# Delta rule on one core: the next unit prepared in six parts, one to each level, over one PSUM bank instead of two

## The chip, the cores and the metric

The kernel runs on one core of one Trainium2 chip. The metric is the device time of one execution in microseconds, as the median of several runs. Engines are named as in the profile: PE (TensorE matmul), PEld (its weight load), DVE (VectorE), ACT (ScalarE), POOL (GpSimd), SP (SyncE). Each engine executes its own list of instructions in order; between engines only semaphores order the work.

## The reference, cut to what matters

The program is two trunk layers of a diffusion backbone for 128 context and 256 latent tokens. Each layer has three token mixers, a merge and an expert layer. The change touches the last step of mixer C, the gated delta rule, with eight heads of width 128, forward and backward:

```python
def gdn_scan(q, k, v, g, beta, s0):
    ...
    decay = jnp.exp(jnp.where(incl, g[..., :, None] - g[..., None, :], -jnp.inf))
    kb = k * beta[..., None]
    a = jnp.where(strict, jnp.einsum('bhnid,bhnjd->bhnij', kb, k) * decay, 0.0)
    t = lax.linalg.triangular_solve(a + eye, ...)          # inverse of a unit triangular matrix
    u = t @ (v * beta[..., None])
    qk = jnp.einsum('bhnid,bhnjd->bhnij', q, k) * decay
    ...
    def step(s, xs):
        u_new = u_c - w_c @ s
        o = qg_c @ s + qk_c @ u_new
        s = s * gl_c + jnp.swapaxes(kd_c, -1, -2) @ u_new
        return s, o
```

So every block of tokens needs two matrices before anything else: the key gram times decay times beta (which is inverted) and the query gram times decay (which multiplies `u_new` at the end).

## The kernel before, in words

The stage `stage_gdn` runs once in each of the two layers. It goes through six units (`GUNITS`), each one tile of 128 tokens in one direction: units 0 and 1 are the context tile forward and backward, units 2 to 5 the two latent tiles. The eight heads of a unit are handled as two groups of four (`hg` 0 and 1), which are interleaved.

A unit inverts its triangular matrix by seven levels (`LEVELS`, n = 0 to 6), doubling the block size each time. Level 0: POOL multiplies the matrix by the level's mask (L1410), PE transposes it (L1473), DVE subtracts it from the identity (L1618) and copies the rows that the next level changes (L1597). Levels 1 to 5: POOL masks the halves it needs (L1407), PE makes the first product (L1445 and L1448), ACT copies it out of PSUM (L1546), PE makes the second product (L1458), DVE subtracts it (L1625) and copies rows for the next level. Level 6 (`LAST`) works with full matrices: `four` on PE (L1437), ACT copies (L1548, L1552), DVE L1633. Then comes the tail: DVE prepares right-hand sides (L1647 to L1651) and u (L1654), PE makes the outputs and the state update (L1437, L1519), DVE adds the outputs (L1663 or L1665, and in latent units L1667 and L1668) and updates the state (L1671, L1672). At the end of a group's tail DVE raises the signal `tail` (L1677), for which POOL waits before level 0 of the next unit.

While a unit is in its levels, the matrices of the next unit v + 1 are prepared in the same lists. A preparation of one group has these steps: POOL writes the masked log decays (`scaled_mask`, L1389, four operations of 128x128); PE sums them down the rows into PSUM bank 6 (`sums`, L1421); DVE subtracts and clips (`exponents`, L1578); ACT takes the exponential (`exps`, L1530); PE makes the key gram in bank 6 and the query gram in bank 7 (`grams`, L1429 and L1431, shown as eight matmul instructions each); DVE multiplies decay by the triangle, the key gram by decay, the query gram by decay, and the key matrix by beta (`pairs`, L1588 to L1591). The last of these raises `pair`. `sums` of one group waits for `pair` of the group before, since bank 6 is read until then.

The order of this work among the levels is written out by hand. For group 0 the mask is made after level 1, sums and exponents after level 1, grams and exponentials after level 2, the pairs after level 3. For group 1 mask, sums and exponents come after level 4, grams and exponentials after level 5, and the pairs in the tail, between u (L1654) and the output sums. Unit 0 is prepared in a prologue, and unit 5 prepares nothing. The buffers of a unit's matrices (`MTS`, `QDS`) are double: unit v uses the pair v % 2.

Of the kernel before, what the change touches and what calls it, by code (L numbers as in the profile page):

```python
# [11 lines left out]
ALU = mybir.AluOpType  # L12
# [5 lines left out]
P = 128  # L18
# [117 lines left out]
def bc(ap, n):  # L136

    return ap.unsqueeze(1).to_broadcast([ap.shape[0], n, ap.shape[1]])
# [7 lines left out]
def build(nc, I, O, debug=None):  # L146
    ctx = ExitStack()
    with ctx:
# [1177 lines left out]
        def stage_gdn(l):  # L1326
# [3 lines left out]
                        " turned tcopy ks r un u out kd snew state supd stored tail")  # L1330
# [42 lines left out]
            with nc.Block(no_gpsimd_drain=True) as block:  # L1373
# [9 lines left out]
                def _(pool):  # L1383
# [9 lines left out]
                    scaled_mask(0, 1)  # L1393
                    for v, (t, d) in enumerate(GUNITS):
                        for n in range(LEVELS):
# [16 lines left out]
                            if v + 1 < U and n in (1, 4):  # L1412
                                scaled_mask(v + 1, int(n == 4))

                @block.tensor
                def _(pe):
# [7 lines left out]
                    def grams(v, hg):  # L1424
                        ts_ = slice(GUNITS[v][0] * P, (GUNITS[v][0] + 1) * P)
                        pe.wait_ge(s["dec"], ug(v, hg))
                        for h in range(4):
                            k = KQT[:, 8 + hg * 4 + h, ts_]
                            nc.tensor.matmul(PS[6][:, h * P:(h + 1) * P], k, k, start=True, stop=True)  # L1429
                        for h in range(4):  # L1430
                            mm = nc.tensor.matmul(PS[7][:, h * P:(h + 1) * P], KQT[:, 8 + hg * 4 + h, ts_],  # L1431
                                                  KQT[:, hg * 4 + h, ts_], start=True, stop=True)
                        mm.then_inc(s["gram"], 1)
# [29 lines left out]
                    for hg in range(2):  # L1463
                        sums(0, hg)
                        grams(0, hg)
                    for v, (t, d) in enumerate(GUNITS):
                        ts_ = slice(t * P, (t + 1) * P)
                        for n in range(LEVELS):
# [26 lines left out]
                            if v + 1 < U:  # L1495
                                if n in (1, 4):
                                    sums(v + 1, int(n == 4))
                                if n in (2, 5):
                                    grams(v + 1, int(n == 5))
# [26 lines left out]
                def _(act):  # L1526
# [14 lines left out]
                    for v, (t, d) in enumerate(GUNITS):  # L1541
                        for n in range(1, LEVELS):
# [10 lines left out]
                            if v + 1 < U and n in (2, 5):  # L1553
                                exps(v + 1, int(n == 5))
# [13 lines left out]
                def _(dve):  # L1568
# [13 lines left out]
                    def pairs(v, hg):  # L1582
                        t, d = GUNITS[v]
                        incl = bc(TRI[:, TRI_LO if d else TRI_UP, :], 4)
                        q, m = QDS[v % 2][hg], MTS[v % 2][hg]
                        dve.wait_ge(s["expd"], ug(v, hg))
                        dve.wait_ge(s["gram"], ug(v, hg))
                        c.link(nc.vector.tensor_tensor(q, q, incl, ALU.mult))  # L1588
                        c.link(nc.vector.tensor_tensor(m, q, bank(6), ALU.mult))
                        c.mark(nc.vector.tensor_tensor(q, q, bank(7), ALU.mult))  # L1590
                        nc.vector.tensor_tensor(m, m, bl(BTA[:, t, d * 8 + hg * 4:d * 8 + hg * 4 + 4], P), ALU.mult)\  # L1591
                            .then_inc(s["pair"], 1)
# [15 lines left out]
                    for hg in range(2):  # L1608
                        exponents(0, hg)
                        pairs(0, hg)  # L1610
                    for v, (t, d) in enumerate(GUNITS):
                        gss = [slice(d * 8 + hg * 4, d * 8 + hg * 4 + 4) for hg in range(2)]
                        for n in range(LEVELS):
# [42 lines left out]
                        if v + 1 < U:  # L1656
                            pairs(v + 1, 1)
# [852 lines left out]
```

## Time and profile before

| what | value |
|---|---|
| time, median of 3 runs | 4593.12 us (4587.8 to 4601.29) |
| profiled execution, span from first to last instruction | 4596.4 us (no other time of it is given) |
| busy: PE, PEld | 3932.0 us (86%), 3268.9 us (71%) |
| busy: DVE, POOL, ACT | 2728.6 us (59%), 1695.7 us (37%), 1550.2 us (34%) |
| the stage of the change, first pass | 821.4 to 1111 us, 289.6 us, mean granted clock 0.82 |
| the stage of the change, second pass | 3108 to 3399 us, 291.0 us, mean granted clock 0.82 |

The profile is of one execution, the times are of others, so a sum made from the profile is compared with its span first. The clock column of a stretch is the TensorE clock that was granted, as a share of full speed: 1.00 stands for 2.4 GHz, 0.50 for 1.2 GHz. In a timeline, neighbouring instructions of one line are merged into one row with a count; the bracket at its end tells how long the engine was idle before it and what released it.

### The profile page before, as it was taken

How to read it: one execution, taken by the hardware profiler on the slowest of the kernel's cores; microseconds unless marked ns; L12 is line 12 of the kernel's file. 1: busy time of each engine (PE TensorE's matmuls, PEld its weight loads, DVE VectorE, ACT ScalarE, POOL GpSimd, SP SyncE). 2: the span in 40 equal slices, each digit the busy share in tenths (PEclk: the TensorE clock that was granted, in tenths of full speed). 3: DMA queues.
4: the chain of work that ended last, by engine and by line, in shares of the span. 5: the costliest groups of instructions: out<-in, count | busy, mean ns of one | idle time of the engine just before them, and what ended most of it. 6: DMA issues, size and time to landing. Idle time of an engine off the chain costs nothing. (4 is left out here: it accounts for less than half of the span.)

```text
span 4596.4 us, 61719 instructions
## 1 busy us (share of the span) xinstructions
PE 3932.0 (86%) x20616; PEld 3268.9 (71%) x20616; DVE 2728.6 (59%) x5840; ACT 1550.2 (34%) x3206; POOL 1695.7 (37%) x1392
## 2 busy tenths in 40 slices
PE   5788798788789979999867887877887999799998
PEld 3567587666688868888645765876666888688876
DVE  3212556564368976669833135564643798766798
ACT  2334433222331282224323344332223313722243
POOL 2245253343333303335332542533433343033353
PEclk8899898888899999999978999987888999999999
DMA  5333331001338829999753333310013297399997
GB/s 200 120 120 112 111 112 65 5 6 54 107 106 312 311 109 350 356 360 367 284 186 114 131 114 117 110 47 8 3 56 122 99 337 277 130 360 350 360 369 274
DMA packets 335082, 819.48 MB, mean 178 GB/s; under 512 B 29548, under 2 KB 109500, under 8 KB 332732
## 3 DMA queue, kind: packets, MB, share of 16 engines
q1 hardware_dynamic: 258772, 530.74, 32.7%
q0 software_dynamic: 73728, 268.47, 15.6%
q10 hardware_dynamic: 2304, 16.78, 0.9%
q8 instruction: 148, 2.42, 0.2%
q14 instruction: 130, 1.06, 0.1%
HBM read 791.15 MB, written 24.74 MB: 178 GB/s over the span
## 5 line engine op out<-in xcount | busy, mean ns | idle before, releaser
L294 POOL TENSOR_TENSOR weight_ring_low<-weight_ring,weights_high 128x512 fp32r<-128x512 f32 x608 | 803.4, 1327 | 1233.5 <-ACT weights_high L265 1233.0
L2102 PE MATMUL bank<-work,weight_ring 128*128 128x256 f32 x4096 | 905.1, 379 | 1.6 <-ACT gates_z L2202 1.6
L2102 PEld LDWEIGHTS bank<-work,weight_ring 128*128 128x128 f32 x4096 | 777.1, 190 | 111.3 <-issue 1.9
L265 ACT ACTIVATE weights_high<-weight_ring 128x512 fp32r<-128x512 f32 x608 | 378.8, 631 | 831.8 <-PE bank L319 311.9
L2118 PE MATMUL bank<-expert_low,expert_gates_split 128*128 128x512 f32 x1024 | 401.0, 392 | 0.0
L318 PE MATMUL bank<-weights_high,h_features_high 128*128 128x512 f32 x672 | 267.7, 398 | 31.9 <-POOL weight_ring_low L294 18.6
L319 PE MATMUL bank<-weights_high,h_features_low 128*128 128x512 f32 x672 | 264.3, 393 | 0.0
L322 PE MATMUL bank<-weight_ring_low,h_features_high 128*128 128x512 f32 x672 | 264.3, 393 | 0.0
L2374 DVE TENSOR_TENSOR expert_gates_split<-work,expert_gates_split 128x256 fp32r<-128x256 f32 x256 | 108.8, 425 | 244.0 <-ACT expert_gates_split L2188 239.7
L2180 ACT ACTIVATE expert_high<-weight_ring 128x1024 fp32r<-128x1024 f32 x128 | 134.5, 1053 | 341.0 <-DMA weight_ring<-in_peer_v_dram 322.7
L335 PE MATMUL bank<-h_features_high,weights_high 128*128 128x384 f32 x640 | 220.2, 344 | 20.2 <-POOL weight_ring_low L294 10.2
L2117 PE MATMUL bank<-expert_high,expert_gates_split 128*128 128x512 f32 x512 | 216.1, 422 | 19.9 <-DVE expert_low L2368 15.2
L2118 PEld LDWEIGHTS bank<-expert_low,expert_gates_split 128*128 128x128 f32 x1024 | 193.6, 189 | 36.0
L2117 PE MATMUL bank<-h_features_high,expert_gates_split 128*128 128x512 f32 x512 | 214.1, 418 | 4.7 <-DVE expert_gates_split L2374 4.7
L336 PE MATMUL bank<-h_features_low,weights_high 128*128 128x384 f32 x640 | 217.7, 340 | 0.0
L339 PE MATMUL bank<-h_features_high,weight_ring_low 128*128 128x384 f32 x640 | 217.5, 340 | 0.0
L2180 ACT ACTIVATE h_features_high<-weight_ring 128x1024 fp32r<-128x1024 f32 x128 | 134.6, 1052 | 229.3 <-DMA weight_ring<-in_peer_v_dram 227.5
L2171 ACT ACTIVATE work<-bank 128x512 f32<-128x512 f32 x128 | 75.3, 589 | 389.7 <-PE bank L2102 389.7
L2119 PE MATMUL bank<-expert_high,expert_gates_split 128*128 128x512 f32 x512 | 201.3, 393 | 0.0
L2119 PE MATMUL bank<-h_features_high,expert_gates_split 128*128 128x512 f32 x512 | 200.0, 391 | 0.0
L1194 DVE SCALAR_TENSOR_TENSOR work<-bank,work 128x125 f32<-128x125 f32 (+2 forms) x576 | 188.0, 409 | 0.0
L318 PEld LDWEIGHTS bank<-weights_high,h_features_high 128*128 128x128 f32 x672 | 128.1, 191 | 69.4 <-POOL weight_ring_low L294 35.0
(417 smaller groups left out, 8628.3 us busy)
## 6 DMA issues: line engine op xcount, KB each, us to landing
weight_ring<-in_peer_u_columns_dram SPq DMA_DIRECT2D x256, 512.0 KB, 6.1
weight_ring<-in_peer_v_dram SPq DMA_DIRECT2D x256, 512.0 KB, 5.5
weight_ring<-in_w_in_dram SPq DMA_DIRECT2D x208, 512.0 KB, 5.3
weight_ring<-in_w_mod_dram SPq DMA_DIRECT2D x32, 1024.0 KB, 5.3
weight_ring<-in_w_branch_dram SPq DMA_DIRECT2D x48, 512.0 KB, 6.9
weight_ring<-in_w_mod_dram SPq DMA_DIRECT2D x32, 512.0 KB, 6.2
weight_ring<-in_peer_wq_dram SPq DMA_DIRECT2D x32, 512.0 KB, 5.5
merged<-gate_matrix_rest SPq DMA_DIRECT2D x32, 512.0 KB, 8.8
```

Of the source, the lines that this page charges most:

```text
L265: nc.scalar.activation(WH[:, k % HIGHS, :], RW[:, j, k, :], ACT.Copy).then_inc(s["high"], 1)
L294: ops.tensor_tensor(RWL[:, j, k, :], RW[:, j, k, :], WH[:, k % HIGHS, :].bitcast(F32), ALU.subtract)\
L318: nc.tensor.matmul(PS[3 * j + t], xh[:, k, rows], WH[:, k % HIGHS, :], start=(k == 0), stop=False)
L319: mm = nc.tensor.matmul(PS[3 * j + t], xl[:, k, rows], WH[:, k % HIGHS, :], start=False, stop=False)
L322: mm = nc.tensor.matmul(PS[3 * j + t], xh[:, k, rows], RWL[:, j, k, :], start=False, stop=(k == KT - 1))
L335: nc.tensor.matmul(out, WH[:, k % HIGHS, cols], HTH[:, k, :], start=(k == 0), stop=False)
L336: mm = nc.tensor.matmul(out, WH[:, k % HIGHS, cols], HTL[:, k, :], start=False, stop=False)
L2102: mm = nc.tensor.matmul(PS[4 + p % 2][:, b * DENSE:(b + 1) * DENSE], UR[:, q % RB, k * P:(k + 1) * P], HTF[:, k, :], start=(k == 0), stop= ...
L2117: nc.tensor.matmul(out, wh, hi[:, cs], start=(n == 0), stop=False)
L2118: nc.tensor.matmul(out, wh, lo[:, cs], start=False, stop=False)
L2119: mm = nc.tensor.matmul(out, wl, hi[:, cs], start=False, stop=(n == N_KEYS - 1))
L2180: nc.scalar.activation(VHI[n % 4], UR[:, q % RB, :], ACT.Copy).then_inc(s["v_high"], 1)
```

## The change

PE's `grams` becomes two functions, `key_grams` and `query_grams`, and DVE's `pairs` becomes `key_pairs` and `query_pairs`. Both grams now go through bank 6, one after the other; bank 7 is left out of the preparation. Two signals are new: `gram_keys` (the key gram is in bank 6) and `pair_keys` (it has been read, and the bank may take the query gram). Each level now carries one part of the preparation, for group 0 in levels 0 to 2 and for group 1 in levels 3 to 5: sums and exponents after levels 0 and 3, key grams, exponentials and key pairs after 1 and 4, query grams and query pairs after 2 and 5. The mask of group 1 is made after level 1, and that of group 0 of unit v + 2 behind the last level of unit v. In the tail no preparation is left.

```diff
@@ POOL
                     scaled_mask(0, 1)
+                    scaled_mask(1, 0)
...
-                            if v + 1 < U and n in (1, 4):
-                                scaled_mask(v + 1, int(n == 4))
+                            if v + 1 < U and n == 1:
+                                scaled_mask(v + 1, 1)
+                        if v + 2 < U:
+                            pool.wait_ge(s["lv"], lev(v, LAST, 0))
+                            scaled_mask(v + 2, 0)
@@ PE
-                    def grams(v, hg):
+                    def key_grams(v, hg):
                         pe.wait_ge(s["dec"], ug(v, hg))
                         for h in range(4):
                             k = KQT[:, 8 + hg * 4 + h, ts_]
-                            nc.tensor.matmul(PS[6][:, h * P:(h + 1) * P], k, k, start=True, stop=True)
+                            mm = nc.tensor.matmul(PS[6][:, h * P:(h + 1) * P], k, k, start=True, stop=True)
+                        mm.then_inc(s["gram_keys"], 1)
+
+                    def query_grams(v, hg):
+                        pe.wait_ge(s["pair_keys"], ug(v, hg))
                         for h in range(4):
-                            mm = nc.tensor.matmul(PS[7][:, h * P:(h + 1) * P], KQT[:, 8 + hg * 4 + h, ts_],
+                            mm = nc.tensor.matmul(PS[6][:, h * P:(h + 1) * P], KQT[:, 8 + hg * 4 + h, ts_],
                                                   KQT[:, hg * 4 + h, ts_], start=True, stop=True)
                         mm.then_inc(s["gram"], 1)
...
                             if v + 1 < U:
+                                if n in (0, 3):
+                                    sums(v + 1, n // 3)
                                 if n in (1, 4):
-                                    sums(v + 1, int(n == 4))
+                                    key_grams(v + 1, n // 3)
                                 if n in (2, 5):
-                                    grams(v + 1, int(n == 5))
+                                    query_grams(v + 1, n // 3)
@@ ACT
-                            if v + 1 < U and n in (2, 5):
-                                exps(v + 1, int(n == 5))
+                            if v + 1 < U and n in (1, 4):
+                                exps(v + 1, n // 3)
@@ DVE
+                    def key_pairs(v, hg):
                         dve.wait_ge(s["expd"], ug(v, hg))
+                        c.link(nc.vector.tensor_tensor(q, q, incl, ALU.mult))
+                        dve.wait_ge(s["gram_keys"], ug(v, hg))
+                        nc.vector.tensor_tensor(m, q, bank(6), ALU.mult).then_inc(s["pair_keys"], 1)
+
+                    def query_pairs(v, hg):
                         dve.wait_ge(s["gram"], ug(v, hg))
-                        c.link(nc.vector.tensor_tensor(q, q, incl, ALU.mult))
-                        c.link(nc.vector.tensor_tensor(m, q, bank(6), ALU.mult))
-                        c.mark(nc.vector.tensor_tensor(q, q, bank(7), ALU.mult))
+                        c.mark(nc.vector.tensor_tensor(q, q, bank(6), ALU.mult))
+                        dve.wait_ge(s["pair_keys"], ug(v, hg))
                         nc.vector.tensor_tensor(m, m, bl(BTA[...], P), ALU.mult).then_inc(s["pair"], 1)
...
                             if v + 1 < U:
+                                if n in (0, 3):
+                                    exponents(v + 1, n // 3)
                                 if n in (1, 4):
-                                    exponents(v + 1, int(n == 4))
-                                if n == 3:
-                                    pairs(v + 1, 0)
+                                    key_pairs(v + 1, n // 3)
+                                if n in (2, 5):
+                                    query_pairs(v + 1, n // 3)
...
-                        if v + 1 < U:
-                            pairs(v + 1, 1)
```

## Rows read from the trace of the kernel before

**Rows 1.** Stretch table of the first pass; columns: stretch, length, busy per engine, clock.

```profile
821.40:1111.00 289.60, 239.35 (x2000) 194.31 (x2000) 169.12 (x405) 60.47 (x137) 108.26 (x132) 0.82 0.02 5
```

**Rows 2.** Groups by line, first pass, DVE and POOL; busy, mean, idle before.

```profile
L1625 DVE TENSOR_TENSOR weight_ring<-weight_ring,bank 128x128 f32<-128x128 f32 x120 | 28.8, 281 | 55.6 <-PE bank L1458 55.4
...
L1410 POOL TENSOR_TENSOR weight_ring<-weight_ring,layer_tables 128x512 f32<-128x512 f32 x24 | 30.1, 1268 | 116.7 <-DVEq L1677 91.1 <-DVE weight_ring L1591 15.8 <-PE bank L1448 9.8
```

**Rows 3.** Timeline of unit 1, PE and DVE; start, length, engine, line, count, idle.

```profile
889.22 1.32 PE L1458 MATMUL bank<-weight_ring 64*128 64x64 f32 x16
...
893.00 1.32 PE L1458 MATMUL bank<-weight_ring 64*128 64x64 f32 x16
...
897.59 1.32 PE L1458 MATMUL bank<-weight_ring 64*128 64x64 f32 x16
...
900.83 1.32 PE L1458 MATMUL bank<-weight_ring 64*128 64x64 f32 x16
...
901.89 0.85 DVE L1591 TENSOR_TENSOR weight_ring<-weight_ring,small 128x512 f32<-128x512 f32 x1
...
902.88 1.10 PE L1421 MATMUL bank<-weight_ring,triangles 128*128 128x512 f32 x2 [0.73 <-DVE weight_ring L1591]
...
905.26 1.32 PE L1458 MATMUL bank<-weight_ring 64*128 64x64 f32 x16
...
906.63 0.49 DVE L1625 TENSOR_TENSOR weight_ring<-weight_ring,bank 128x128 f32<-128x128 f32 x2 [0.17 <-PE bank L1458]
...
907.51 1.06 PE L1431 MATMUL bank<-work 128*128 128x128 f32 x8
...
908.40 1.95 PE L1437 MATMUL bank<-weight_ring 128*128 128x128 f32 x16
```

**Rows 4.** Timeline of the tails of units 0 and 2, ACT, POOL, DVE, PE.

```profile
883.61 0.60 ACT L1562 ACTIVATE work<-bank 128x512 f32<-128x512 f32 x1 [1.19 <-PE bank L1437]
...
883.97 2.49 POOL L1410 TENSOR_TENSOR weight_ring<-weight_ring,layer_tables 128x512 f32<-128x512 f32 x2 [13.96 <-DVEq L1677]
...
959.26 1.49 DVE L1654 TENSOR_TENSOR weight_ring<-bank,small 128x512 f32<-128x512 f32 x2
...
961.00 1.06 PE L1519 MATMUL bank<-gdn_states,work 128*128 128x128 f32 x8
...
963.31 0.68 DVE L1663 COPY h_tokens<-bank 128x512 f32<-128x512 f32 x1
```

**Rows 5.** Timeline of unit 3's first levels, PE.

```profile
972.56 0.64 PE L1445 MATMUL bank<-triangles,weight_ring 128*128 128x128 f32 x2
...
973.99 0.66 PE L1445 MATMUL bank<-triangles,weight_ring 128*128 128x128 f32 x2 [0.17 <-DVE weight_ring L1597]
...
975.21 1.97 PE L1458 MATMUL bank<-weight_ring 64*128 64x64 f32 x16
977.11 2.07 PE L1421 MATMUL bank<-weight_ring,triangles 128*128 128x512 f32 x2
978.98 0.64 PE L1445 MATMUL bank<-triangles,weight_ring 128*128 128x128 f32 x2
...
981.42 1.32 PE L1458 MATMUL bank<-weight_ring 64*128 64x64 f32 x16
```

**Rows 6.** Stretch table of four stretches at half clock, both layers; columns as in rows 1.

```profile
844.80:858.40 13.60, 13.54 (x89) 10.00 (x88) 5.44 (x18) 2.48 (x5) 6.45 (x10) 0.50 0.00 1
...
967.80:981.30 13.50, 10.59 (x66) 7.09 (x66) 7.68 (x18) 1.47 (x3) 7.73 (x11) 0.50 0.00 1
...
1063.30:1097.40 34.10, 30.22 (x215) 24.08 (x216) 14.10 (x45) 11.01 (x32) 11.28 (x13) 0.50 0.00 0
...
3309.30:3319.40 10.10, 8.71 (x54) 5.86 (x54) 5.26 (x14) 1.23 (x3) 6.79 (x10) 0.50 0.01 3
```

**Rows 7.** Timeline of the prologue, PE and DVE.

```profile
827.08 2.07 PE L1429 MATMUL bank<-work 128*128 128x128 f32 x8 [1.22 <-DVE weight_ring L1578]
...
833.02 0.68 DVE L1591 TENSOR_TENSOR weight_ring<-weight_ring,small 128x512 f32<-128x512 f32 x1
```

More of the change, by code:

```diff
@@ L1329, in stage_gdn @@
             s = signals("chain squares mean root mg gb dec gram pair expd lv xdone xcopy ydone updated"
-                        " turned tcopy ks r un u out kd snew state supd stored tail")
+                        " turned tcopy ks r un u out kd snew state supd stored tail gram_keys pair_keys")
             BUF = RING.rearrange("p (b h n) -> p b h n", b=16, h=4)
@@ L1428, in grams @@
                             k = KQT[:, 8 + hg * 4 + h, ts_]
-                            nc.tensor.matmul(PS[6][:, h * P:(h + 1) * P], k, k, start=True, stop=True)
+                            mm = nc.tensor.matmul(PS[6][:, h * P:(h + 1) * P], k, k, start=True, stop=True)
+                        mm.then_inc(s["gram_keys"], 1)
+                    def query_grams(v, hg):
+                        ts_ = slice(GUNITS[v][0] * P, (GUNITS[v][0] + 1) * P)
+                        pe.wait_ge(s["pair_keys"], ug(v, hg))
                         for h in range(4):
-                            mm = nc.tensor.matmul(PS[7][:, h * P:(h + 1) * P], KQT[:, 8 + hg * 4 + h, ts_],
+                            mm = nc.tensor.matmul(PS[6][:, h * P:(h + 1) * P], KQT[:, 8 + hg * 4 + h, ts_],
                                                   KQT[:, hg * 4 + h, ts_], start=True, stop=True)
@@ L1464, in _ @@
                         sums(0, hg)
-                        grams(0, hg)
+                        key_grams(0, hg)
+                        query_grams(0, hg)
                     for v, (t, d) in enumerate(GUNITS):
@@ L1580, in exponents @@
                         ins.then_inc(s["dec"], 1)
-                    def pairs(v, hg):
-                        t, d = GUNITS[v]
-                        incl = bc(TRI[:, TRI_LO if d else TRI_UP, :], 4)
+                    def key_pairs(v, hg):
+                        incl = bc(TRI[:, TRI_LO if GUNITS[v][1] else TRI_UP, :], 4)
                         q, m = QDS[v % 2][hg], MTS[v % 2][hg]
                         dve.wait_ge(s["expd"], ug(v, hg))
+                        c.link(nc.vector.tensor_tensor(q, q, incl, ALU.mult))
+                        dve.wait_ge(s["gram_keys"], ug(v, hg))
+                        nc.vector.tensor_tensor(m, q, bank(6), ALU.mult).then_inc(s["pair_keys"], 1)
+                    def query_pairs(v, hg):
+                        t, d = GUNITS[v]
+                        q, m = QDS[v % 2][hg], MTS[v % 2][hg]
                         dve.wait_ge(s["gram"], ug(v, hg))
-                        c.link(nc.vector.tensor_tensor(q, q, incl, ALU.mult))
-                        c.link(nc.vector.tensor_tensor(m, q, bank(6), ALU.mult))
-                        c.mark(nc.vector.tensor_tensor(q, q, bank(7), ALU.mult))
+                        c.mark(nc.vector.tensor_tensor(q, q, bank(6), ALU.mult))
+                        dve.wait_ge(s["pair_keys"], ug(v, hg))
                         nc.vector.tensor_tensor(m, m, bl(BTA[:, t, d * 8 + hg * 4:d * 8 + hg * 4 + 4], P), ALU.mult)\
@@ L1609, in _ @@
                         exponents(0, hg)
-                        pairs(0, hg)
+                        key_pairs(0, hg)
+                        query_pairs(0, hg)
                     for v, (t, d) in enumerate(GUNITS):
```

## The prediction, made before the changed kernel was run

> **What bounds the kernel now.** I read the busy shares and the forty slices of the page first, then the stretches of the two passes through the delta-rule stage, then that stage's groups of instructions by line, and at last its timeline unit by unit. The change touches only this stage, which runs once in each of the two layers for about 290 us [rows 1], together some 580 of the 4596.4 us span. In it TensorE (PE) is marked busy 239 of 290 us, VectorE (DVE) 169, GpSimd (POOL) 108, ScalarE (ACT) 60, DMA next to nothing. No engine is full; what the reader is to see is a loop of waits. DVE's L1625, which ends every level, sat idle 55.6 us for PE's second product L1458, and POOL's L1410, which begins a unit, sat idle 91.1 us for DVE's last signal of the unit before [rows 2]. So time is set by (a) the chain of one level, first product, ACT copy, second product, DVE update, and (b) the chain between units, DVE's tail, POOL's mask product, transposes. Work for the next unit costs only where it is in front of these on an in-order engine.
>
> Three facts of the chain carry the sum. At full clock, starts of L1458 lie 3.78 us apart when one sums product stands between, 4.59 with the sixteen gram matmuls, 3.24 with nothing of PE's, 4.43 with sums that first waited 0.73 us for DVE's pairs, and 3.14 from the last L1458 to the final level with grams between [rows 3]. At half clock a level with sums takes 6.21 us (975.21 to 981.42) [rows 5]. And the granted clock is half in the first levels of most units: four rows stand for ten such stretches: unit 0's (13.6 us), unit 3's (13.5 us), that of the second layer's unit 4 (10.1 us), and unit 5's, which prepares nothing and stayed at half for 34.1 us [rows 6].
>
> **The change part by part.** Matmuls, DVE operations, exponentials and masks are the same in number. Ten preparations (five units, two layers) are cut differently, so I cost positions.
>
> *PE in the levels.* The sixteen gram matmuls that followed levels 2 and 5 become eight after levels 1 and 2 and eight after 4 and 5; one sums product moves from level 1 to level 0, the other from 4 to 3. A step with eight gram matmuls should equal one with sums: the sums stand 1.10 us on PE (L1421), eight grams 1.06 (L1431), and part of either lies in PE's wait for DVE. Sums cost a step 3.78 - 3.24 = 0.54 us, sixteen grams 4.59 - 3.24 = 1.35; eight lie between a quarter of that step's growth and half, 0.34 and 0.68, and I take the sums' 0.54, so 3.78 for each. Level 2 to the final level is now 4.59 + 3.24 + 4.43 + 3.14 = 15.40 us. After: three steps of 3.78, and a last one where PE is free after eight matmuls, at about 907.5, while DVE's last update ends at 906.63 + 0.49 = 907.12 [rows 3]; the final level then begins near 907.4 instead of 908.40, so 2.14. Sum 13.48, gain 1.92 a unit. Seven units (1 to 4, without the second layer's unit 1) have that; the other three, at half clock until level 3, gain about 1.4 (two steps of 3.78 and one of 2.14 for 10.81, and a little in the step at half). 7 x 1.92 + 3 x 1.4 = 17.6. The 0.73 us wait for L1591 is in this; it goes since group 0's pairs now end a level before the next sums. Next late there is PE itself, then the DVE update.
>
> *DVE in the levels.* Each level gets two operations of 0.69 us or one set of exponents of 1.13. Counted from the end of a level's second product at full clock, DVE's updates and copies take 0.9 us, the sums or grams are done at 1.1, so the two operations end at 2.3 to 2.6; the next L1625 is due at 3.1 (3.78, less the 1.32 of the product, plus half of it for group 0). Cost nothing, cover 0.5 us. Without it, every 0.1 us late in all six slots costs 6 us over ten preparations. Waiting in DVE's list behind the new wait for the key grams is exactly that L1625, and PE's next level behind it. ACT's exponentials stand a level earlier behind its copies; ACT is busy 60 of 290 us [rows 1]. POOL's mask of group 0 moves from level 1 of the unit to the final level of the unit before, where POOL then has only its long wait for DVE [rows 2]; one mask, not two, remains among the levels. Nothing taken for either.
>
> *The tail.* Four pair operations stood between DVE's u and the output sums. In a latent unit u ends at 959.26 + 1.49 = 960.75, PE's first output is done at 961.00 + 1.06 = 962.06, and DVE begins only at 963.31 [rows 4]. Without the pairs it begins near 962.15: 1.15 us, not the 2.8 us of the four operations. In a context unit ACT's second state copy, done at 883.61 + 0.60 = 884.21, becomes the bound of group 1: POOL's second product starts near 884.55 instead of 885.2 (883.97 + 2.49 - 1.27), 0.65 us. Per layer 3 x 1.15 + 2 x 0.65 = 4.75, together 9.5 us.
>
> *Sums after level 0.* Here PE had no slack: group 0's next level begins at 972.56, before the transposes' row is over. At half clock the sums step is 978.98 - 977.11 = 1.87 us, and 0.17 of it fills the wait at 973.99 [rows 5]: 1.70 us lost. At full clock half of 1.87 less the wait for DVE: 0.5 (bounds 0 and 0.94). Eight units at half, two at full: 14.6 us lost.
>
> *The clock.* In five of the eight preparing units with a half stretch (units 2 to 4 of the first layer, 3 and 4 of the second) it ended within 3 us after the first sums, as in unit 3, sums to 979.18 and half to 981.3 [rows 5, 6]; in the other three after the grams, as in unit 0 at 858.4. The sums now come 977.11 - 972.56 = 4.55 us earlier. If the rise follows them, 4.55 us at half become 4.55 x 3.78 / 6.21 = 2.77: 1.78 us saved a unit, 8.9 in five. Bounds: at worst the rise comes a whole level later than now in all eight, 8 x (6.21 - 3.78) = 19.4 lost; at best all eight rise earlier and the two stretches behind context units go altogether, each at least 10.1 x (1 - 3.78 / 6.21) = 3.9, 8 x 1.78 + 7.8 = 22. I take 8.9: in those five the rise came behind the sums, and in unit 5, which has none, it stayed away.
>
> *Prologue.* Grams and pairs were 827.08 to 833.70 [rows 7]. In series: key grams to 829.0, product 829.8, query grams to 831.7, two operations to 833.2. Gain 0.45, four times; the clock, full for the second sums now, may take it back (1.5). I take 1.
>
> *A rule against it.* The trace shows PE waiting for DVE on bank 6 only once a unit, 0.73 us [rows 3]. The Trainium skill, "PSUM — Partial Sum Buffer", section "Summary: rules for kernel authors", says to aim matmuls at a different bank from the one being read and to guard by bank. By that, one bank would make PE stand still for DVE's reading, as in the prologue, 0.8 us at each of twenty changes, 16 us and a sum of 6 instead of 22. I don't take it: a whole level lies between the key product's reading and the query grams.
>
> **Sum.** 17.6 + 9.5 - 14.6 + 8.9 + 1.0 = 22.4 us. Against the profiled execution, 4596.4 us from first to last instruction (no other time of it is shown), 4574.0. The median of the three runs, 4593.12, lies 3.3 below, so the forecast is 4570.7, said as 4571.
>
> **Rivals.**
> 1. *The clock gives nothing*: half stretches end at the same instants as now. For it: three units needed the grams, which are halved. Against: five did not. Gain 22.4 - 8.9 = 13.5, 4580. This is on the edge of 0.3% (13.8 us), which is about what a measurement of this kernel can tell from no change.
> 2. *The clock gives more*: the context falls go and all eight stretches shorten. For it: the gap shrinks, and every level has a dense part. Against: the tails of the latent units stay the longest gaps of PE, and lose only 1.15 us. 22.4 - 8.9 + 22 = 35.5, 4558.
> 3. *Slower: the half clock stays.* The one dense block of sixteen is gone; if eight don't raise the clock, a unit runs at half like unit 5 [rows 6]. It decides from one level more on: in all eight units that is 8.9 lost and 19.4 more, 22.4 - 28.3 = -6, 4599. Through three levels, 4638. Against: the sums, no larger than eight grams, raised it in five.
> 4. *DVE overruns its cover*: pairs late for L1625 by 0.5 us in three of six slots, 15 us of ten preparations, 4586. For it: L1591 took 0.85 instead of 0.68 beside POOL's products [rows 3, 7]. Against: 0.5 us of cover.
>
> **How the numbers follow.** Forecast 0.50, rival 1 0.20, rival 2 0.15, rival 3 0.08, rival 4 0.07. The forecast's own spread of 8 us leaves it nearly all faster; rival 1 falls half on each side of the bound, rival 4 within it. Faster 0.48 + 0.10 + 0.14 = 0.72, same 0.20, slower 0.08. The range takes in rivals 1, 2 and 4 with the runs' own spread (4587.8 to 4601.3): 4550 to 4592.
>
> **What would show it.** Right: in a unit at full clock, L1458 starts about 3.8 us apart at every level and the final level 2.1 us behind the last; DVE's output sum directly behind PE's first output; L1421 after level 0 and never idle for DVE; half stretches of units 2 to 4 some 4 us shorter; the stage some 11 us shorter per layer. Wrong: L1625 waiting behind L1589 or L1590 of the new parts, half stretches reaching past level 3, or steps over 4 us at full clock.

## The result and the profile after

The changed kernel takes 4549.84 us (median of 4 runs, 4544.38 to 4551.72), the kernel before 4591.75 beside it (4587.8 to 4601.29): ratio 0.9904, interval 0.989 to 0.9918. It is faster by 42 us, 0.8 to 1.1% of the time; the forecast was 22 us, and its range ended at 4550. Span of the profiled executions: 4596.4 us before, 4549.9 after.

| first, second pass of the stage | before | after |
|---|---|---|
| first mask to last product of the stage | 288.7, 292.2 us | 265.4, 265.5 us |
| prologue (to the transposes of unit 0) | 18.7, 19.0 | 20.3, 20.3 |
| tail of a context, a latent unit (final level to next transposes) | 14.04, 18.94 | 12.70, 17.73 |
| unit 5 | 46.7, 46.4 | 46.35, 46.35 |

These are differences of starts in the timeline (for the end of the stage, the start of its last product). The two passes gave 23.3 and 26.7, together 50.0 us; the span fell by 46.5, so 3.5 us were lost outside the stage (0.3 ahead of it, 2.4 between the passes, 0.8 behind the second), where both kernels have the same instructions.

The stretch table of the kernel after shows where the clock was half. Columns as in [rows 1]: stretch, length, busy PE, PEld, DVE, ACT, POOL, then the clock.

```profile
821.60:1087.00 265.40, 227.86 (x1999) 186.95 (x2000) 167.82 (x403) 60.55 (x137) 107.42 (x132) 0.86 0.02 5
3088.00:3353.00 265.00, 227.55 (x1996) 186.61 (x1997) 167.55 (x403) 60.57 (x137) 106.97 (x132) 0.86 0.02 5
820.80:848.10 27.30, 16.50 (x50) 10.63 (x50) 10.72 (x23) 1.26 (x3) 12.93 (x19) 0.50 0.00 1
883.00:917.00 34.00, 30.91 (x313) 25.60 (x311) 22.70 (x58) 9.15 (x18) 17.61 (x22) 1.00 0.06 17
954.00:960.80 6.80, 4.89 (x26) 2.98 (x26) 3.95 (x9) 0.49 (x1) 5.81 (x8) 0.50 0.01 2
998.30:1008.50 10.20, 9.41 (x54) 6.92 (x54) 5.41 (x16) 1.50 (x3) 6.21 (x9) 0.50 0.01 3
1042.70:1073.40 30.70, 27.80 (x206) 22.36 (x207) 12.12 (x42) 9.97 (x31) 11.26 (x13) 0.50 0.00 1
```

Two rows of the kernel before belong beside it, the falls of unit 2 in the first pass and of unit 1 in the second:

```profile
923.40:933.50 10.10, 9.84 (x64) 6.44 (x64) 5.12 (x14) 1.47 (x3) 6.31 (x10) 0.50 0.09 25
...
3176.20:3189.70 13.50, 13.26 (x86) 10.12 (x87) 5.27 (x19) 2.48 (x5) 6.05 (x9) 0.50 0.00 1
```

The reader is to see three things against these and [rows 1, 6]. The stage's mean clock rose from 0.82 to 0.86. Unit 0 was at half until 858.4, 18.4 us after its transposes; now until 848.1, 6.2 us after them, though the prologue ahead of it is wholly at half. And between 848.1 and 954.0 there is no half stretch at all: units 1 and 2 run at full clock from end to end, in both passes. Before, unit 2 of the first pass fell for 10.2 us and unit 1 of the second for 13.7. Units 3 and 4 still fall, for 6.8 and 10.2 us instead of 13.7 and 13.7 (first pass); unit 5, which the change doesn't touch, stays at half for 30.7.

PE's timeline of unit 1, kernel after, answers to [rows 3] (columns as there; L1467 is the second product, L1425 the sums, L1446 the final level):

```profile
880.67 0.66 PE L1483 MATMUL bank<-triangles,weight_ring 128*128 128x128 f32 x4 [1.12 <-POOL weight_ring L1411]
881.16 1.02 PE L1425 MATMUL bank<-weight_ring,triangles 128*128 128x512 f32 x2
...
883.47 1.32 PE L1467 MATMUL bank<-weight_ring 64*128 64x64 f32 x16
...
887.16 1.32 PE L1467 MATMUL bank<-weight_ring 64*128 64x64 f32 x16
...
890.85 1.32 PE L1467 MATMUL bank<-weight_ring 64*128 64x64 f32 x16
892.10 1.12 PE L1425 MATMUL bank<-weight_ring,triangles 128*128 128x512 f32 x2
...
894.50 1.32 PE L1467 MATMUL bank<-weight_ring 64*128 64x64 f32 x16
...
898.20 1.32 PE L1467 MATMUL bank<-weight_ring 64*128 64x64 f32 x16
...
900.44 1.95 PE L1446 MATMUL bank<-weight_ring 128*128 128x128 f32 x16
...
913.14 0.66 PE L1483 MATMUL bank<-triangles,weight_ring 128*128 128x128 f32 x4 [0.36 <-POOL weight_ring L1411]
```

The starts of L1467 lie 3.69, 3.69, 3.65 and 3.70 us apart, and the final level 2.24 behind the last: 16.97 us in place of 19.18 (889.22 to 908.40). From the final level to the transposes of unit 2 (L1483) it is 12.70 us, the tail. The sums at 892.10 no longer wait. The groups by line of the first pass show PE's new wait and the two waits of [rows 2] (count, busy, mean ns, idle before and its releaser):

```profile
L1411 POOL TENSOR_TENSOR weight_ring<-weight_ring,layer_tables 128x512 f32<-128x512 f32 x24 | 30.2, 1268 | 97.4 <-DVEq L1695 70.6 <-PE bank L1457 13.7 <-DVE weight_ring L1608 13.1
...
L1643 DVE TENSOR_TENSOR weight_ring<-weight_ring,bank 128x128 f32<-128x128 f32 x120 | 29.0, 283 | 36.4 <-PE bank L1467 36.2
...
L1440 PE MATMUL bank<-work 128*128 128x128 f32 x96 | 15.7, 313 | 1.7 <-DVE weight_ring L1600 1.7
```

L1440, the query grams behind the wait for bank 6, was idle 1.7 us in twelve preparations; both prologue rounds have 0.85 of it, so nothing is left for the ten in the levels. L1643, the update that ends a level, still waits for PE alone (36.2 of 36.4 us; 55.4 before, [rows 2]). POOL's wait for DVE's last signal fell from 91.1 to 70.6 us.

The prologue, PE, kernel after:

```profile
827.40 2.07 PE L1433 MATMUL bank<-work 128*128 128x128 f32 x8 [1.22 <-DVE weight_ring L1590]
830.33 2.07 PE L1440 MATMUL bank<-work 128*128 128x128 f32 x8 [0.85 <-DVE weight_ring L1600]
833.87 2.05 PE L1425 MATMUL bank<-weight_ring,triangles 128*128 128x512 f32 x2 [1.47 <-DVE weight_ring L1608]
837.14 2.08 PE L1433 MATMUL bank<-work 128*128 128x128 f32 x8 [1.22 <-DVE weight_ring L1590]
840.07 2.08 PE L1440 MATMUL bank<-work 128*128 128x128 f32 x8 [0.85 <-DVE weight_ring L1600]
```

And the same lines before, which had 1.33 us for the second sums:

```profile
833.85 1.33 PE L1421 MATMUL bank<-weight_ring,triangles 128*128 128x512 f32 x2 [3.00 <-DVE weight_ring L1591]
```

### The profile page after: what moved, and what is told of

Read it like the earlier page. It is cut to its first block and busy times, and to the rows that moved or that the text cites. A ratio compares the mean times of both kernels' runs of the same rounds, so it can differ in the third digit from the quotient of the medians.

```text
span 4549.9 us, 61719 instructions
## 1 busy us (share of the span) xinstructions
PE 3905.5 (86%) x20616; PEld 3250.2 (71%) x20616; DVE 2726.0 (60%) x5840; ACT 1550.1 (34%) x3206; POOL 1698.5 (37%) x1392
## 5 line engine op out<-in xcount | busy, mean ns | idle before, releaser
L318 PE MATMUL bank<-weights_high,h_features_high 128*128 128x512 f32 x672 | 267.8, 399 | 32.2 <-POOL weight_ring_low L294 18.7
L335 PE MATMUL bank<-h_features_high,weights_high 128*128 128x384 f32 x640 | 220.0, 344 | 20.3 <-POOL weight_ring_low L294 10.2
```

The source lines that it names most:

```text
L318: nc.tensor.matmul(PS[3 * j + t], xh[:, k, rows], WH[:, k % HIGHS, :], start=(k == 0), stop=False)
L335: nc.tensor.matmul(out, WH[:, k % HIGHS, cols], HTH[:, k, :], start=(k == 0), stop=False)
```

## The experiments

Two theories stood against each other for the falls that went. A: the gap between two units got shorter, since DVE's pairs left the tail. B: a dense product, the sums, now stands behind level 0. In the kernel before, the same unit fell in one pass and not in the other (unit 1: full in the first, half in the second), so a single unit's fall proves little, and the times of several runs are put beside it. The ratios below are to the kernel before, timed beside each experiment; its median was 4597.99 us beside the tail, the sums, group 0 late and the query pairs, 4594.62 beside the last two experiments and 4596.72 beside the others, against 4591.75 beside the kernel after. So where two medians of different sets are compared, a difference of some 6 us tells nothing.

**The tail alone.** Kernel before, with group 1's pairs at level 5:

```diff
-                                if n == 3:
-                                    pairs(v + 1, 0)
+                                if n in (3, 5):
+                                    pairs(v + 1, n // 5)
...
-                        if v + 1 < U:
-                            pairs(v + 1, 1)
```

> The kernel before with one edit: DVE's four pair operations of group 1 stand behind level 5 instead of in the tail; sums, grams and masks stay where they were. Theory A (the clock gain comes from the shorter gap of PE between units): tails of 14.04 and 18.94 us become 12.7 and 17.7, 12.5 us over ten units, and the starts of the first layer's unit 2 and the second layer's unit 1 run at full clock as in the changed kernel, which by unit 1 against unit 2 of the first layer is worth 3.5 to 5 us each: about 4571 us. Theory B (it comes from the dense sums product now standing right behind level 0): the tails shorten alike, the half stretches stay: about 4579 us.

Measured: 4589.17 us against 4597.99, ratio 0.9984 (0.9974 to 0.9994), some 7 us. The tails became 12.70 and 17.72 us as in the kernel after (behind unit 2 19.39 and 18.02), 10.7 us in all. Unit 1 kept full clock in both passes, unit 2 still fell for 6.8 us. The gain is less than either theory asked, less even than the tails' own 10.7. Part of these comes back: group 1's transposes of the next unit, 1.23 us behind group 0's before, now follow by 1.78, and unit 1's first second product starts 4.41 us after the transposes instead of 3.93. Over the four units behind a context tail that is 1.9 us, which leaves 8.8; the interval of the gain is 3 to 12 us. A gain of the clock from the shorter tail alone is therefore not seen in the median. The profiled execution (4583.08, the fastest of ten) saved 18.8 us in the stage; which stretches fell in the others isn't seen.

**The sums alone.** Kernel before, with group 0's sums and exponents behind level 0 and its mask a unit earlier (group 1's mask moves to level 1, as in the change); PE's part of the edit:

```diff
-                                if n in (1, 4):
+                                if n in (0, 4):
                                     sums(v + 1, int(n == 4))
```

> The kernel before with one edit: mask, sums and exponents of group 0 stand a level earlier (mask at the end of the unit before, sums and exponents behind level 0); grams of sixteen matmuls, their two banks and the pairs in the tail stay. Theory A (gap): start to first second product grows by 0.5 to 1.7 us a unit, the level 1 to 2 step falls from 6.21 to 4.6 us at half or from 3.79 to 3.24 at full, the half stretches begin as before: within 5 us of the kernel before, 4587 to 4597. Theory B (early dense work): the clock stays full in the context units and rises 3 to 7 us earlier in units 3 and 4: 15 to 20 us faster, 4572 to 4577.

Measured: 4584.89, ratio 0.9973 (0.9963 to 0.9983), some 12 us. Between A and B. Units 1 and 2 fell for 3.4 us only, unit 3 for 17.1; unit 0's half stretch ended 8.7 us after its transposes in both passes (18.4 and 21.3 before, 6.2 and 6.3 in the kernel after), with the tails as before (14.05 and 18.94). So the earlier end in unit 0 goes with the sums; with the tail alone it was 12.2 and 18.7. But the sums alone don't keep units 1 and 2 at full, as the kernel after does with its shorter tails:

```profile
883.30:886.70 3.40, 3.40 (x13) 1.92 (x14) 2.42 (x7) 0.00 (x0) 2.97 (x5) 0.50 0.16 48
```

**The kernel after, group 0 late.** Everything of the change but group 0's place: sums behind level 1, both grams and the pairs at level 2 (the query grams in bank 7):

```diff
-                                if n in (0, 3):
+                                if n in (1, 3):
                                     sums(v + 1, n // 3)
-                                if n in (1, 4):
-                                    key_grams(v + 1, n // 3)
+                                if n in (2, 4):
+                                    key_grams(v + 1, n // 4)
```

> The changed kernel with group 0 put back: sums behind level 1, both its grams (bank 7 again for its query gram) and all its pairs at level 2; group 1 stays in three parts at levels 3 to 5, and the tail stays free. Theory A (gap): units 1 and 2 keep the full clock, units 3 and 4 start like those of the kernel before (7.05 us to the first second product, then 6.21 instead of 8.5 and 3.69), about 4 us over four such units and some more for the step with sixteen matmuls (4.6 against 3.69, less 3.24 against 3.69): 4552 to 4560. Theory B (early dense work): units 1 and 2 fall to half again and unit 0 rises only behind its grams: 4568 to 4576.

Measured: 4571.82, ratio 0.9947 (0.9931 to 0.9964): about half of the change's gain is lost with the tails still short, as B said. Its stretches of units 1 and 2 (columns as above):

```profile
883.80:890.60 6.80, 6.80 (x48) 4.54 (x46) 3.25 (x12) 0.98 (x2) 4.21 (x7) 0.50 0.05 14
921.40:928.20 6.80, 6.80 (x48) 4.51 (x47) 3.25 (x12) 0.98 (x2) 4.07 (x7) 0.50 0.02 5
```

Both fall, and in these stretches PE is marked busy all of the 6.80 us; up to the sums at 887.68 that is with transposes and with products of 128x64 and 64x64. The idle time lies ahead of the fall, 0.37 and 1.11 us before unit 1's two rows of transposes and 0.19 behind them. The kernel after has the same first two (0.36 and 1.12), has its sums directly behind them, and stays at full. Why the tail alone kept unit 1 at full and this kernel doesn't was not isolated; they also differ in sixteen grams behind level 5 against eight.

**A product that nobody reads.** To tell whether it is the sums themselves or only that PE has dense work there, the same kernel got one more 128x512 product on constants behind level 0, into bank 7, which nothing reads:

```diff
+                    def dense():
+                        nc.tensor.matmul(PS[7], TRI[:, TRI_ONE, :], TRI[:, 0:4, :].rearrange("p a n -> p (a n)"),
+                                         start=True, stop=True)
...
+                                if n == 0:
+                                    dense()
```

> The kernel with group 0 put back (sums behind level 1, both grams at level 2), and one product of 128x512 on constants, whose result nobody reads, behind level 0 of units 0 to 4. It adds PE work only. Theory B (a dense product behind level 0 is what keeps or raises the clock): the falls in units 1 and 2 (6.8 us each) go or shorten to 3.4, those of units 3 and 4 shorten by 3 to 4 us; each unit pays 0.6 to 1.7 us behind level 0 and gains 1.9 to 2.4 in the step from level 1 to 2, net 4 to 14 us below that kernel's 4571.8: 4558 to 4568. Rival (it was the earlier sums and exponents as such, or DVE's order): half stretches stay, only the price of ten products is added: 4578 to 4585.

Measured: 4558.48 (4556.28 to 4561.76, against 4570.5 to 4573.61 without it), ratio 0.992 (0.9903 to 0.9936). More work on PE made the kernel 13 us faster. Units 1 and 2 are at full clock from end to end:

```profile
879.40:914.50 35.10, 32.01 (x315) 26.05 (x315) 23.38 (x58) 9.30 (x19) 17.76 (x22) 1.00 0.06 16
914.50:954.60 40.10, 35.79 (x346) 29.66 (x346) 31.17 (x76) 12.21 (x35) 17.76 (x22) 1.00 0.05 14
```

This shows B as far as units 1 and 2 go: with the short tails, a dense product behind level 0 is enough to keep them at full, read or not. The short tail has its share: with the sums alone both units fell for 3.4 us, and with both edits on the kernel before (below) unit 1 stays at full. The run also parts the loss of the kernel with group 0 late: unit 1 takes 37.45 us with group 0 late, 35.11 with the product, 34.25 in the kernel after, so 2.3 us of 3.2 are the clock and 0.9 the sixteen grams behind one level (a step of 4.58 instead of 3.69).

**The query pairs back in the tail.** Kernel after, group 1's two query operations back between u and the output sums:

```diff
-                                if n in (2, 5):
-                                    query_pairs(v + 1, n // 3)
+                                if n == 2:
+                                    query_pairs(v + 1, 0)
...
+                        if v + 1 < U:
+                            query_pairs(v + 1, 1)
```

> The changed kernel with two of the four pair operations of group 1 (the query pairs, 1.4 us) put back between u and the output sums. Theory A (gap): the tails grow by 0 to 0.3 us in latent units and by less in context units from the DVE operations themselves, since DVE waited there for PE anyway (the four cost 1.2); the clock falls in units 1 and 2 come back only if that is enough to lengthen the gap: 4550 to 4560. Theory B (early dense work): the clock is the same, 4550 to 4553.

Measured: 4550.36, ratio 0.9897 (0.988 to 0.9913), no change, and tails of 12.70 and 17.73 as without it. Since the tails did not grow, this doesn't part A from B: the time lies in the range of both. DVE's wait in a latent tail of the kernel after shows the room:

```profile
944.73 1.49 DVE L1674 TENSOR_TENSOR weight_ring<-bank,small 128x512 f32<-128x512 f32 x2
947.56 0.69 DVE L1681 COPY h_tokens<-bank 128x512 f32<-128x512 f32 x1 [1.34 <-PE bank L1531]
```

Two operations of 0.69 us fill this 1.34 us; what cost a latent tail 1.2 us was that there were four.

**Two banks.** Kernel after with the query grams in bank 7 and without PE's wait for the key pair:

```diff
-                        pe.wait_ge(s["pair_keys"], ug(v, hg))
...
-                            mm = nc.tensor.matmul(PS[6][:, h * P:(h + 1) * P], KQT[:, 8 + hg * 4 + h, ts_],
+                            mm = nc.tensor.matmul(PS[7][:, h * P:(h + 1) * P], KQT[:, 8 + hg * 4 + h, ts_],
```

> The changed kernel with the query grams in bank 7 again and PE's wait for the read key gram taken out with it; the six parts stay. Theory B (the six parts and their places, not the bank, made the gain): the steps of the levels stay 3.69, 3.69, 3.66, 3.69 and 2.25 us, and only the prologue shortens, from 20.34 to about 18.5 us, as it was before the change: 3 to 4 us, 4546 to 4548. Rival (one bank costs in the levels too): steps with grams fall below 3.6 us, 10 us or more, 4540 or less.

Measured: 4548.57 (4543.69 to 4560.64), ratio 0.9899 (0.9876 to 0.9921), the same as the kernel after. The level steps are the same to 0.01 us (3.69, 3.69, 3.66, 3.69, 2.25). The prologue fell from 20.34 to 16.86 and 17.90 us, with a clock that rose in between; but in the profiled execution units 3 and 4 were at half for 17.1 us in three cases of four (6.8 and 10.2 in the kernel after), which cost more than the prologue gave. One bank costs the levels nothing. Why those stretches were longer stays open.

**The product in unit 5.** If dense work holds the clock, it should help where the change did nothing: the kernel after with `dense()` behind levels 0 to 5 of unit 5:

```diff
+                            elif n < LAST:
+                                dense()
```

> The changed kernel with one such product on constants behind each of levels 0 to 5 of unit 5, which has no preparation. Theory B: unit 5 no longer stays at half for 30.7 us; its steps of 4.59 us become 5.5 once and then 3.7, its tail runs at full from the first instruction, 46.35 becomes about 43.5 us, 5 to 6 us in both layers although PE does more: 4544 to 4546. Rival (the clock of unit 5 is low for another reason than missing dense work): each product costs 1.5 us at half, 12 to 18 us slower, 4562 to 4568.

Measured: 4539.95 (4534.57 to 4542.1), ratio 0.9874 (0.9857 to 0.989), 10 us less than the kernel after and a little better than expected; in the two passes unit 5 takes 40.7 and 41.4 us instead of 46.35, 10.6 us less. Stretches of unit 5 and its half part:

```profile
1041.80:1082.50 40.70, 35.93 (x319) 27.81 (x320) 23.43 (x60) 10.91 (x32) 11.26 (x13) 0.96 0.00 1
1044.90:1048.30 3.40, 2.98 (x8) 1.71 (x8) 1.52 (x3) 0.00 (x0) 2.06 (x3) 0.50 0.00 0
```

Half lasted 3.4 us (6.8 in the second pass) instead of 30.7, and a step 3.66 instead of 4.59 us.

**The gap filled.** Kernel after, with such products in PE's idle time behind the latent tails, one ahead of group 0's transposes and two ahead of group 1's, in units 3 to 5:

```diff
+                                if n == 0 and v > 2:
+                                    for _ in range(1 + hg):
+                                        dense()
```

> The changed kernel with three such products on constants in PE's idle time behind latent tails: one ahead of the first transposes of units 3, 4 and 5 (PE idle 1.33 us there), two ahead of group 1's (idle 2.83 us). Theory A' (the remaining falls come from these gaps): units 3 and 4 stay at full, 8.5 us to the first second product becomes 6.3 and the step of 5.5 in unit 4 becomes 3.7; unit 5 stays at full, its steps 3.24 instead of 4.59; 10 to 14 us a layer, 4522 to 4530. Rival (the fall comes from the light levels, not from the gap): nothing but the price of products that don't fit their gaps, 4550 to 4556.

Measured: 4526.81 (4523.71 to 4529.24), ratio 0.985 (0.9834 to 0.9867), 23 us less than the kernel after. PE at the start of unit 3, first in the kernel after, then here (L1483 and L1490 are the transposes):

```profile
952.42 0.66 PE L1483 MATMUL bank<-triangles,weight_ring 128*128 128x128 f32 x4 [1.33 <-POOL weight_ring L1411]
955.90 1.11 PE L1483 MATMUL bank<-triangles,weight_ring 128*128 128x128 f32 x4 [2.83 <-POOL weight_ring L1411]
956.81 1.92 PE L1425 MATMUL bank<-weight_ring,triangles 128*128 128x512 f32 x2
...
960.90 1.32 PE L1467 MATMUL bank<-weight_ring 64*128 64x64 f32 x16
```

```profile
951.78 1.02 PE L1445 MATMUL bank<-triangles 128*128 128x512 f32 x2
953.28 0.66 PE L1490 MATMUL bank<-triangles,weight_ring 128*128 128x128 f32 x4 [0.47 <-POOL weight_ring L1411]
953.77 1.88 PE L1445 MATMUL bank<-triangles 128*128 128x512 f32 x4
956.76 0.65 PE L1490 MATMUL bank<-triangles,weight_ring 128*128 128x128 f32 x4 [1.10 <-POOL weight_ring L1411]
957.25 1.02 PE L1425 MATMUL bank<-weight_ring,triangles 128*128 128x512 f32 x2
...
959.56 1.32 PE L1471 MATMUL bank<-weight_ring 64*128 64x64 f32 x16
```

From the first transposes to the first second product it is 8.48 us there and 6.28 here, and the transposes themselves wait no longer than before: they lie 3.48 us apart in both, set by POOL. Unit 5 went from 46.35 to 37.09 us. No unit is at half any more but the start of unit 0. Unit 5 has no sums and no grams in its levels 1 to 5 here either, only transposes and products of 128x64 and 64x64 with idle times of up to 0.56 us between them, and it keeps the full clock to its end:

```profile
1035.30:1072.40 37.10, 31.24 (x312) 25.44 (x312) 23.63 (x60) 10.73 (x32) 11.23 (x13) 1.00 0.00 1
```

So in this run such levels didn't end a full clock; in the kernel after they failed to end a half one. The edit both fills the gap and adds dense work there, and the two are not told apart.

**Both edits on the kernel before.** The tail and the early sums together, grams still in blocks of sixteen and two banks, to see whether the cut into eight matters:

> The kernel before with both single edits together: group 0's mask, sums and exponents a level earlier, and group 1's pairs behind level 5 instead of in the tail; grams of sixteen matmuls in two banks stay. If the clock follows the dense product behind level 0 together with the shorter tail, units 1 and 2 stay at full, and what is left to the changed kernel is the splitting of grams and pairs: steps of 3.14 + 4.58 + 3.14 + 4.27 + 3.14 = 18.3 us instead of 17.0, 13 us over ten units, and some 3 us less in the prologue: 4557 to 4563. If the even spread of the grams is itself what keeps the clock, units 1 and 2 fall to half as they did with the tail or the sums alone: 4572 to 4580.

Measured: 4568.08 (4565.7 to 4572.14), ratio 0.9946 (0.9928 to 0.9964), between the two. It keeps some 26 of the change's 42 us. Its two halves gave 7 and 12; the intervals (16 to 33 us here, 3 to 12 and 8 to 17 there) don't show that together they are worth more than their sum. Here level 1 carries nothing of PE's, and unit 2 falls there. PE of unit 2 (L1462 is the second product):

```profile
923.54 1.32 PE L1462 MATMUL bank<-weight_ring 64*128 64x64 f32 x16
925.68 0.41 PE L1449 MATMUL bank<-triangles,weight_ring 128*128 128x128 f32 x2 [0.83 <-DVE weight_ring L1601]
...
927.56 1.97 PE L1462 MATMUL bank<-weight_ring 64*128 64x64 f32 x16
929.46 2.07 PE L1433 MATMUL bank<-work 128*128 128x128 f32 x8
```

After an idle 0.83 us behind level 1 the second product takes 1.97 instead of 1.32 us; half lasted from 926.6 to 933.4, and as long in the second pass. The empty level 1 can't be all of it, since unit 1 has it too, with an idle 0.82 us, and stays at full. Units 3 and 4 fell for 3.4 and 6.8 us only, so half stretches in units 1 to 4 are together as long as in the kernel after. The 18 us by which it stops short are, as an estimate, mostly the steps themselves: from the first second product to the final level, at full clock, it takes 18.3 to 18.8 us here and 17.0 there, 13 to 18 us over ten preparations.

**All that helped.** The gap filled, two banks, and nine such products in the prologue (two ahead of each sums, one behind it, three ahead of unit 0's transposes; the expectation counts ten):

```diff
+                        for _ in range(2):
+                            dense(3)
                         sums(0, hg)
+                        dense(3)
                         key_grams(0, hg)
                         query_grams(0, hg)
+                    for _ in range(3):
+                        dense(3)
```

> The changed kernel with the query grams in bank 7 and no wait for the read key gram, the dense products on constants behind latent tails (now into bank 6), and ten such products in the prologue (two ahead of each sums, one between sums and grams, three ahead of level 0) into bank 3. If the prologue's half clock can be ended in the same way: prologue 20.35 to 16 us or less and unit 0's start 7.3 to some 6 us, 5 to 6 us a layer below the gap-filled kernel's 4526.8: 4515 to 4519. If the products in the prologue only stand in the way of sums and grams: prologue not shorter than the two-bank kernel's 16.9 to 17.9, 4520 to 4524.

Measured: 4508.63 us (4501.37 to 4513.79), ratio 0.9822 (0.9803 to 0.9841), better than expected: 86 us less than the kernel before, 41 less than the one after. The two passes, and PE in the prologue:

```profile
823.90:1065.60 241.70, 219.46 (x2036) 175.14 (x2036) 167.88 (x403) 60.18 (x137) 107.92 (x132) 0.99 0.02 6
3063.10:3304.70 241.60, 219.37 (x2035) 175.10 (x2036) 168.29 (x403) 60.18 (x137) 106.93 (x132) 0.99 0.02 6
```

```profile
823.94 3.51 PE L1444 MATMUL bank<-triangles 128*128 128x512 f32 x4 [3.65 <-PEq L1216]
827.29 1.02 PE L1425 MATMUL bank<-weight_ring,triangles 128*128 128x512 f32 x2
...
829.53 1.16 PE L1433 MATMUL bank<-work 128*128 128x128 f32 x8 [0.36 <-DVE weight_ring L1601]
```

The clock is full from the first sums on; the prologue takes 15.9 us, and unit 0 33.1 instead of 36.95.

## Why the prediction fell short, step by step

*Levels (17.6): right, a little low.* A step at full clock is 3.69, not 3.78, and the last 2.25, not 2.14. Unit 1's five steps gave 2.21 us where 1.92 was said; for ten preparations that is 22.1.

*DVE in the levels (0): right.* The cover was put at 0.5 us; in unit 1 DVE stands idle 0.34 to 0.83 us for PE ahead of the first L1643 of each level. Rival 4 did not happen.

*Tail (9.5): 12.6.* The mechanism was right. A latent unit gained 1.21 (said: 1.15). A context unit's first group gained 1.34 us as well, since its signal too stood behind the pairs; the prediction counted the second group alone, 0.65. But of the 1.34 the 0.48 us come back that the tail alone showed in the next unit, as its group 1 now comes later than group 0. Net 0.86, and 10.7 for all the tails; the sum below counts the 0.48 with the next step.

*Prologue (1.0): minus 3.0.* For group 0 the count held (first mask to second sums 12.58 before, 12.27 after). For group 1 there was nothing to gain, as unit 0's transposes don't wait for its pairs, but the wait of 0.85 us is paid; and the second sums found the clock half, 2.05 instead of 1.33 us. The text allowed for the clock and not for the wait.

*Sums after level 0 and the clock (minus 14.6 and plus 8.9, so minus 5.7): plus 18.0.* This is the step that failed. From a unit's start to its first second product the sums cost some 1.5 us at half (8.48 to 8.53 for 7.04; said 1.70). At full it is 0.65 (4.58 for 3.93; said 0.5), of which 0.48 come with the shorter tail, so the sums themselves cost less than said. What failed is the count: "Eight units at half, two at full". Four were at half up to about that product and four at full, and the two units 0 even gained 0.5 and 0.7 us there, as their half stretch ended sooner; in all 5.6 us lost. On the other side the steps gained 23.6 us beyond the 22.1 of the levels, where 8.9 were said: 9.7 since the half stretch of the units 0 ends in their first level, 8.8 since units 1 and 2 no longer fall, 5.1 in units 3 and 4.

The reason is in the prediction's own text, on the wrong side of the account. It took the sums behind level 0 as a load, since "PE had no slack" there, and as something that the rise follows; it did not ask what they do to a unit that is still at full clock. With the shorter tails ahead of them, they keep it there. Rival 2 had just this ("the context falls go", 4558), for the shorter gap and the dense part in each level, at 0.15; of its two reasons the second is the one that the runs show (the unread product brings back 13 us with the tail unchanged). The first gave no more by itself than its tails are worth (some 7 us, 8.8 by the timeline), and has its share beside the second: with the sums alone unit 1 still fell, with sums and short tail it did not. Its counter-argument held too: the latent units' gaps stayed, and units 3 and 4 fall still.

*The rule against it.* It was rightly not taken: PE waits for the bank in the prologue alone, 0.85 us a group, and the levels' steps are the same with two banks. The Trainium skill ("PSUM — Partial Sum Buffer", section "Summary: rules for kernel authors") says to target a different bank from the one being read; in the levels of this kernel that brought nothing, as a whole level lies between reader and writer.

The sum by what was measured: 22.1 + 18.0 + 12.6 - 3.0 + 0.3 in unit 5 = 50.0 us of the stage. Not settled: the 3.5 us outside the stage; why units 3 and 4 fall for 3.4 to 17.1 us in kernels whose lists are alike there; and why unit 1 kept the full clock with the tail alone, without a dense product behind level 0.

## What to carry to other kernels

Read the granted clock unit by unit before costing a move on PE: a piece of work put where PE would be idle or on small tiles can pay for itself by holding the clock, and a price taken at half clock must be asked for every unit again, since the change may alter which units pay it. In a loop of waits, try dense work spread over all its steps and in its longest gap, even products that nobody reads, and measure what it does to the clock. A wait for a bank cost nothing here where a whole level lay between reader and writer, and 0.85 us a group where the steps stood in series.

## What had not been expected of the hardware

Added work made the kernel faster: six unread 128x512 products in unit 5 of each pass gave 10 us, nine in its gaps 23 us, and these with nine in the prologue and the second bank 41 us. A busy PE did not bring the clock back: unit 5 stayed at half for 30.7 us while PE was marked busy 27.8 of them, with transposes and products of 128x64 and 64x64 and at most 0.17 us of idle time within its levels 1 to 3; with one 128x512 product to each level, half ended after 3.4 to 6.8 us. With the gap at its start filled, the same unit ran the same levels at full clock from end to end. The same kernel before fell in a unit in one pass and not in the other, so one profile of it doesn't tell whether a fall belongs to it.
